# Half swap of three 32-wide rotary groups: transfers of 16 partitions instead of a permutation product

**Trace summary.** One profiled execution on the slowest core, in us unless ns is written; L12 is line 12 of the kernel. 1 busy time (PEld: TensorE's weight loads), 2 busy tenths in 40 slices (PEclk: granted clock), 3 DMA queues, 4 the chain that ended last, 5 costly groups with the idle time before them and its releaser, 6 DMA issues.

```text
span 2552.2 us, 29966 instructions
## 1 busy us (share of the span) xinstructions
PE 2485.4 (97%) x11892; PEld 1885.3 (74%) x11892; DVE 1437.7 (56%) x2741; ACT 1060.5 (42%) x1823; POOL 277.2 (11%) x288
## 2 busy tenths in 40 slices
PE   7999999999999999999999999999999999999998
PEld 5876667644457767888888888777788788787786
DVE  6546765577777978654545455865532333434534
ACT  5545554312144555343332333477642444522222
POOL 0034420000001655000100000100000000100000
PEclk9999999999999999999999999999999999999999
DMA  6311113699963102222122221323214223042120
GB/s 183 92 53 34 34 50 141 249 426 425 425 239 103 34 25 100 99 99 99 66 100 99 99 99 36 100 66 100 66 66 128 71 67 99 34 149 66 66 99 33
DMA packets 187471, 294.95 MB, mean 116 GB/s; under 512 B 29504, under 2 KB 132672, under 8 KB 179136
## 3 DMA queue, kind: packets, MB, share of 16 engines
q1 hardware_dynamic: 183952, 282.50, 32.2%
q0 software_dynamic: 2160, 7.87, 0.8%
q10 hardware_dynamic: 1216, 2.62, 0.3%
HBM read 288.25 MB, written 4.19 MB: 115 GB/s over the span
## 4 chain that ended last, share of the span: by engine, by line
PE 61%; DVE 5%; ACT 3%; issue 1%; POOL 1%; DVEq 0%; POOLq 0%
PE ps L328 17%; PE ps L330 17%; PE ps L329 17%; PE ps L336 5%; PE ps L2423 2%; DVE ps L2278 1%; PE ps L357 1%; PE ps L348 1%; POOL x L2748 0%; ACT L3347 0%; ACT L3329 0%; PE ps L3243 0%; PE ps L2457 0%; ACT L3334 0%; ACT t L2474 0%
## 5 line engine op out<-in xcount | busy, mean ns | idle before, releaser
L314 DVE TENSOR_TENSOR ws1l<-w,ws1h 128x1024 fp32r<-128x1024 f32 (+2 forms) x113 | 121.3, 1074 | 130.3 <-ACT ws1h L303 130.3
L314 DVE TENSOR_TENSOR ws0l<-w,ws0h 128x1024 fp32r<-128x1024 f32 (+1 forms) x112 | 121.0, 1080 | 115.9 <-ACT ws0h L303 115.6
L303 ACT ACTIVATE ws1h<-w 128x1024 fp32r<-128x1024 f32 (+2 forms) x125 | 117.9, 943 | 116.2 <-PE ps L330 113.0
L303 ACT ACTIVATE ws0h<-w 128x1024 fp32r<-128x1024 f32 (+1 forms) x124 | 117.0, 943 | 105.7 <-PE ps L330 105.6
L314 DVE TENSOR_TENSOR ws2l<-w,ws2h 128x1024 fp32r<-128x1024 f32 (+1 forms) x93 | 105.4, 1133 | 96.7 <-ACT ws2h L303 96.6
L336 PE MATMUL ps<-arena 128*128 128x512 f32 (+12 forms) x440 | 122.1, 473 | 4.3 <-ACT arena L859 3.3
L303 ACT ACTIVATE ws2h<-w 128x1024 fp32r<-128x1024 f32 (+1 forms) x93 | 90.6, 974 | 85.3 <-PE ps L330 85.3
L328 PE MATMUL ps<-hpc_hi,ws1h 128*128 128x512 f32 x304 | 120.9, 398 | 2.3 <-DVE t L1330 1.1
L2278 DVE SCALAR_TENSOR_TENSOR ps<-arena,ps 128x512 f32<-128x512 f32 x182 | 122.8, 748 | 0.0
L330 PE MATMUL ps<-hpc_hi,ws1l 128*128 128x512 f32 x304 | 118.5, 390 | 0.0
L329 PE MATMUL ps<-hpc_lo,ws1h 128*128 128x512 f32 x304 | 118.3, 389 | 0.0
(11 more groups left out here) (715 smaller groups left out, 6537.2 us busy)
## 6 DMA issues: line engine op xcount, KB each, us to landing
w<-in_w_gate_up SPq DMA_DIRECT2D x32, 2048.0 KB, 17.9
w<-in_w_in SPq DMA_DIRECT2D x39, 1024.0 KB, 5.9
w<-in_w_down SPq DMA_DIRECT2D x32, 1024.0 KB, 16.3
w<-in_w_ff SPq DMA_DIRECT2D x16, 2048.0 KB, 8.5
w<-in_w_in SPq DMA_DIRECT2D x51, 512.0 KB, 5.3
w<-in_w_in SPq DMA_DIRECT2D x11, 2048.0 KB, 7.8
w<-in_w_branch SPq DMA_DIRECT2D x6, 2048.0 KB, 8.0
w<-in_w_out SPq DMA_DIRECT2D x4, 2048.0 KB, 7.9
```

Source lines behind the costliest of these rows:

```text
L303: A_(e).activation(as_source(pair_of(t)[0], t), tiles[t][1], ACT.Copy).then_inc(*e.inc(hi, ("hi", t)))
L314: e.go.tensor_tensor(p[1], tiles[t][1], p[0].bitcast(F32), ALU.subtract).then_inc(*e.inc(lo, ("lo", t)))
```

**Timings so far.**

- median of three runs: 2553.02 us (2552.87 to 2556.79)
- span of the profiled execution: 2552.2 us
- TensorE busy: 2485.4 us, 97%
- VectorE busy: 1437.7 us, 56%
- ScalarE busy: 1060.5 us, 42%
- the three permutation products, in the span: at 107.68, 114.01 and 120.34 us

**Task.**

```python
def rope(x, pos):
    half = x.shape[-1] // 2
    inv_freq = ROPE_THETA ** (-jnp.arange(half, dtype=jnp.float32) / half)
    ang = pos.astype(jnp.float32)[:, :, None] * inv_freq
    cos = jnp.cos(ang)[:, :, None, :]
    sin = jnp.sin(ang)[:, :, None, :]
    x1, x2 = xf[..., :half], xf[..., half:]
    return jnp.concatenate([x1 * cos - x2 * sin, x1 * sin + x2 * cos], axis=-1)
...
proj = jnp.einsum('bsd,dc->bsc', h, w_in)
qa, ka, va, qi, ki, wi, qb, kvb, gb, gate_a, gate_b = jnp.split(proj, SPLIT_POINTS, axis=-1)
...
qi = rope(qi.reshape(bsz, L, IDX_HEADS, IDX_DIM), positions)
ki = rope(ki[:, :, None, :], positions)[:, :, 0]
```

**Change tried.** The permutation matrix and its products go. ScalarE, after its copy of such a group, waits for that copy and issues eight transfers of 16 partitions by 512 elements that write the swapped halves into one of two buffers in SBUF (`work`). VectorE multiplies that buffer, instead of a PSUM bank, by the sine. The sign is put into the 32-wide sine table, as a scale of -1 or 1 per partition in the activation that makes it.

```diff
-for _name, _w in [..., ("swap64", 128), ("swap32", 128),
+for _name, _w in [..., ("swap64", 128), ("sgn32", 1),
...
+    put("sgn32", np.where(np.arange(P)[:, None] % 32 < 16, -1.0, 1.0).astype(np.float32))
...
+        in_half = [signal("s_half0"), signal("s_half1")]
...
-                e.go.activation(dst, dst, ACT.Sin).then_inc(*e.inc(ev, (tag, "sin", w, j)))
+                e.go.activation(dst, dst, ACT.Sin, scale=sgn32 if w and j else 1.0).then_inc(*e.inc(ev, (tag, "sin", w, j)))
...
+                if kind == "rope32":
+                    r = nth[g]
+                    e.wait_ge(*ev(("p1", g)))
+                    e.wait_ge(*dv(("sw", r - 2)))
+                    for q in range(8):
+                        to, of = 16 * q, 16 * (q ^ 1)
+                        e.go.dma_start(work[r % 2][to:to + 16, :], dst[of:of + 16, :]
+                                       ).then_inc(*e.inc(in_half[r % 2], ("half", r) if q == 7 else None, 16))
                 act_hi(e, p1_ahead(g))
...
-                e.wait_ge(*(mm(("sw", r)) if narrow else ev(("p1", g))))
-                e.go.tensor_tensor(s[:], ps[5 + r % 3][:], sin, ALU.mult).then_inc(*e.inc(dv, ("sw", r)))
+                e.wait_ge(*(in_half[r % 2](("half", r)) if narrow else ev(("p1", g))))
+                e.go.tensor_tensor(s[:], work[r % 2] if narrow else ps[5 + r % 3][:], sin, ALU.mult).then_inc(*e.inc(dv, ("sw", r)))
...
-            def swap(g):
-                r = nth[g]
-                e.wait_ge(*in_rest("con"))
-                e.wait_ge(*ev(("p1", g)))
-                if r >= 3:
-                    e.wait_ge(*dv(("sw", r - 3)))
-                products(e, ps[5 + r % 3][:], [(sw32, raw_of(g))], ("sw", r))
...
-                if g and first[g - 1][5] == "rope32":
-                    swap(g - 1)
```

More of the change, by code:

```diff
@@ L37 @@
 _n = 0
-for _name, _w in [("ident", 128), ("ones", 128), ("cm", 512), ("swap64", 128), ("swap32", 128),
+for _name, _w in [("ident", 128), ("ones", 128), ("cm", 512), ("swap64", 128), ("sgn32", 1),
                   ("cmpb", 4 * 32), ("cmp1", 4 * 32), ("invf", 2), ("rcnt", 64), ("iota", 32), ("tri", 128), ("tok", 24)]:
@@ L58, in shape_constants @@
     put("cm", cm)
-    for name, w in (("swap64", 64), ("swap32", 32)):
+    put("sgn32", np.where(np.arange(P)[:, None] % 32 < 16, -1.0, 1.0).astype(np.float32))
+    for name, w in (("swap64", 64),):
         m = np.zeros((P, P), np.float32)
@@ L237, in build @@
         ident, ones = C("ident"), C("ones")
-        sw64, sw32 = C("swap64"), C("swap32")
+        sw64, sgn32 = C("swap64"), C("sgn32")
         def vcol(name, k):
```

**Effect.** The kernel needs nearly the same time, 0.13% more.

The changed kernel takes 2559.57 us against 2555.99 us for the kernel before in the same comparison (20 executions each). The ratio is 1.0013, with an interval of 1.0007 to 1.0019: slower by 1.8 to 4.9 us. Two of the changed kernel's executions, of 2805.19 and 4196.23 us, ran at a mean granted clock of 0.85 and 0.56 instead of above 0.99, and are left out of the ratio. In the profiled execution the span is 2557.7 us, TensorE is busy for 2486.3 us, and 24 more transfers are on ScalarE's queue.

What follows compares the result with a forecast made beforehand. TensorE was taken to bound the kernel; 2.6 us of removed products against waits of 2.9 and 1.4 us and later gate products summed to a loss of 4 to 5 us: 2557.3 us, range 2552.0 to 2562.5.

Steps and rivals of the forecast that it cites:

- The gain from the removed products: TensorE's stream: three permutation products taken out, about 0.87 us each, 2.6 us in all.
- The first wait: TensorE, ready at 107.7, stands 2.9 us for the split that the first group's issues move from 102.99 to 108.2.
- the way to the other side: ScalarE: a short transfer costs only about 0.35 us, both splits nearly in time, time 2552; chance of faster 0.07.
- The second wait: Next group: ScalarE issues to 115, VectorE's split part done at 117.4, TensorE ready at 116.0 stands 1.4 us.
- The landing: Transfers land 5.3 us or more after issue; VectorE's second rotation also waits for its landing.
- The gate products: TensorE's gate products start near 125 to 126 instead of 120.8, after VectorE's two rotations and 3.2 us of splitting.
- the third group's issues: ScalarE's issues for the third group delay nothing that TensorE needs; no size given.
- The loss: Whole kernel: 4 to 5 us lost in sum, carried through since TensorE is 97% busy afterwards; slower 0.43.

**Why the prediction was right, and where its steps were off.**

**The main cause.** The changed kernel is slower because ScalarE issues eight small transfers for each group, one after another at about 0.6 us, ahead of the next weight split in its program. Take the stage from the start of ScalarE's copy of the first 32-wide group to that of its last gate copy. With the transfers left out, and the products too, it takes 32.24 us; with eight transfers a group on ScalarE 39.45 us; with four 34.47 us; with all 24 on SyncE 33.91 us. The kernel before takes 34.87 us. So the transfers cost 7.2 us, of which 5.5 lie in ScalarE's order, and the removed products give back 2.6 us: 4.6 us net in the profiled executions, and a ratio of 1.0013 (1.0007 to 1.0019) in time. This sum holds in that order only: take the products away, then add the transfers. With the transfers in place TensorE waits 4.8 us in the stage, and 5.5 us of unused products put ahead of the two weight tiles it waits for left the stage at 39.45 us. So in the changed kernel the removed products most likely saved nothing; a kernel with both transfers and products was not run.

**The gain from the removed products** was put at 2.6 us, as TensorE was without idle time there. Without transfers the stage fell by 2.63 us and the kernel took 0.9986 of the time before (0.9976 to 0.9996). This size was right for a kernel without transfers, although it depends on VectorE: its gate low parts then ended at 117.78 us, 0.9 us before the first gate product.

**The first wait** was put at 2.9 us, from 0.62 us an issue taken from transfers already in the kernel. TensorE waited 2.77 us, and eight issues took 5.07 us. The cheaper issue of about 0.35 us, named as the way to the other side, did not occur: the median was 0.61 us for 32 KB over 16 partitions, against 0.62 us for the older ones of 64 KB.

**The second wait** was put at 1.4 us and was 0.82. Two things that the forecast left out met here. ScalarE's second set of issues began 1.45 us after its copy, since it waited for VectorE to finish with an earlier rotation, which VectorE reached late because its own input from ScalarE was late. That wait is the code's guard of a buffer, and VectorE had last used that buffer at 74.43 us; it is part of the 5.5 us, and its own share was not measured. And TensorE's clock fell to 1.2 GHz after the first wait, which made the group of products behind it 1.62 us longer, so it asked for the next split later. With unused products filling the waits the clock stayed at 2.4 GHz, the group was that much shorter, and the stage was still 39.45 us. The chain that sets this stage runs through ScalarE and VectorE and not through TensorE's products.

**The landing** was put at 5.3 us or more, and as a possible hold on the second rotation. The first group's transfers did land 5.2 us after issue in the median, beside weight loads, with 305 to 360 GB/s moving in all; those of the second group, which the step was about, took 2.0 us, when these loads were over. With ScalarE issuing, neither of the first two rotations waited for a landing; the third did, for 1.19 us, behind the gate columns' low parts, where TensorE did not need it. With SyncE issuing VectorE waited 0.86 and 1.29 us for landings in the first two, and issue and landing together left 1.67 us of the stage.

**The gate products** were forecast to start at 125 to 126 us and started at 125.13, with the stage begun 0.58 us earlier than before: 23.2 us into it, where the forecast comes to 22.5 to 23.5. That it fits this closely is in part luck. By the forecast's own figures the second rotation would have waited about 1 us for its landing (issues to 115, 5.3 us more to land, against a first rotation done near 119.3), which did not happen; and the 1.45 us by which the second set of issues began late was not foreseen. The two misses largely offset each other. That the third group's issues delay nothing TensorE needs was right: from the first gate product to the stage's end it took 16.24 us, and 16.18 without transfers. The loss was put at 4 to 5 us and the stage lost 4.6 us. The forecast of 2557.3 us was reckoned from a time before of 2553.02 us, which was 2555.99 us in the larger comparison; so it stands for 4.3 us more, where 3.6 us were measured (1.8 to 4.9). Whether all of the stage's loss is carried to the end cannot be told within that interval.

The Trainium skill, in "DMA: Bandwidth & Descriptors" under "Issuing engines are not separate DMA queues", says that issuing from several engines saves only the sequencer's time to initiate a transfer, "which is usually small relative to the DMA itself". In this trace one issue took 0.61 us and a landing 2.0 to 5.2 us in the median of a group, so a single issue is indeed the shorter part. But eight issues in a row took 5.07 us, and moving them to SyncE gave back 5.5 us of the stage, because of what stood behind them.

**What to carry to other kernels.**

Before moving a partition exchange from TensorE to transfers, count the issues and look at what stands behind them in the issuing engine's program: each held ScalarE for 0.61 us here, and the split behind them fed TensorE. The number of transfers and the engine that issues them mattered more here than the bytes: with the same bytes, four issues a group in place of eight took 5.0 us off the stage, and SyncE in place of ScalarE 5.5 us. A product that costs the busiest engine 0.87 us can be cheaper than 5 us of issue on an engine that is 42% busy.

**What the runs showed of the hardware.**

- A transfer of 32 KB over 16 partitions held ScalarE's queue for a median of 0.61 us, and SyncE's for 0.59 us (24 in 15.82 us, the gaps between the groups included); four of 64 KB over 32 partitions took 2.44 to 2.64 us, 0.61 to 0.66 us each.
- Such a transfer landed 5.2 us after issue in the median while 305 to 360 GB/s were moved in all, weight loads for the most part, and after 2.0 us with at most 62 GB/s.
- The profile shows the cause of a late split as "issue" with 5.15 us, beside a queue row of 5.07 us; ScalarE's busy time does not grow by it (1061.1 against 1060.5 us).
- After a wait of 2.77 us TensorE's clock was granted at 0.50 from 111 to 114 us, and full again by 115. After the 0.82 and 1.23 us waits it stayed at 1.00.
